# A two-layer decoder on one core: order of ScalarE's and DVE's work beside the even mixer's projections

**Profiler page.** One profiled execution on the slowest core, in us unless ns is written; L12 is line 12 of the kernel. 1 busy time (PEld: TensorE's weight loads), 2 busy tenths in 40 slices (PEclk: granted clock), 3 DMA queues, 4 the chain that ended last, 5 costly groups with the idle time before them and its releaser, 6 DMA issues. The chain is left out here.

```text
span 2149.4 us, 27350 instructions
## 1 busy us (share of the span) xinstructions
PE 2014.3 (94%) x11189; PEld 1618.7 (75%) x11189; DVE 1066.8 (50%) x1706; ACT 896.9 (42%) x1653; POOL 221.3 (10%) x225
## 2 busy tenths in 40 slices
PE   7969989999999989999999999998999989989988
PEld 6658868888888777666888888877787778856567
DVE  4556545434434452565543443455435655455763
ACT  5553234323223553566432322346334442245552
POOL 1011000000000000242000000000000034133440
PEclk9989999999999999999999999999999999999999
DMA  4211112332322222211233232222221156500001
GB/s 139 78 59 41 41 40 89 98 98 98 98 98 79 98 68 86 71 40 40 88 98 98 98 98 98 79 78 75 89 95 43 44 163 169 157 21 21 21 3 67
DMA packets 122481, 169.93 MB, mean 79 GB/s; under 512 B 7482, under 2 KB 83654, under 8 KB 122358
## 3 DMA queue, kind: packets, MB, share of 16 engines
q1 hardware_dynamic: 114502, 150.47, 21.7%
q0 software_dynamic: 5504, 14.58, 2.5%
q10 hardware_dynamic: 2352, 3.15, 0.4%
HBM read 158.22 MB, written 2.10 MB: 75 GB/s over the span
## 5 line engine op out<-in xcount | busy, mean ns | idle before, releaser
L412 DVE TENSOR_TENSOR WL<-RAW,WH 128x1024 fp32r<-128x1024 f32 (+1 forms) x283 | 345.9, 1225 | 397.3 <-ACT WH L482 396.9
L482 ACT CAST WH<-RAW 128x1024 fp32r<-128x1024 f32 (+1 forms) x283 | 293.0, 1038 | 393.2 <-PE PSUM L516 393.1
L516 PE MATMUL PSUM<-XH,WH 128*128 128x512 f32 (+4 forms) x1128 | 423.0, 375 | 7.8 <-DVE XL L412 4.4
L516 PE MATMUL PSUM<-XH,WL 128*128 128x512 f32 (+4 forms) x1128 | 414.3, 367 | 0.0
L516 PE MATMUL PSUM<-XL,WH 128*128 128x512 f32 (+4 forms) x1128 | 414.3, 367 | 0.0
L516 PE MATMUL PSUM<-WH,HP 128*128 128x512 f32 x1024 | 317.9, 390 | 1.9 <-DVE WL L412 1.9
L516 PE MATMUL PSUM<-WH,XH 128*128 128x512 f32 (+1 forms) x608 | 242.5, 399 | 20.2 <-DVE WL L412 13.6
L516 PEld LDWEIGHTS PSUM<-XH,WH 128*128 128x128 f32 (+3 forms) x1128 | 213.4, 189 | 46.9 <-DVE XL L412 4.8
L516 PEld LDWEIGHTS PSUM<-XL,WH 128*128 128x128 f32 (+3 forms) x1128 | 213.3, 189 | 37.1 <-issue 3.4
L516 PEld LDWEIGHTS PSUM<-XH,WL 128*128 128x128 f32 (+3 forms) x1128 | 212.7, 189 | 35.2
L516 PE MATMUL PSUM<-WL,XH 128*128 128x512 f32 (+1 forms) x608 | 235.1, 387 | 0.0
(11 more groups left out here) (236 smaller groups left out, 2497.8 us busy)
## 6 DMA issues: line engine op xcount, KB each, us to landing
RAW<-in_w_mlp_dram SPq DMA_DIRECT2D x64, 1024.0 KB, 5.2
RAW<-in_nsa_w_in_dram SPq DMA_DIRECT2D x14, 1024.0 KB, 5.5
RAW<-in_w_in_e_dram SPq DMA_DIRECT2D x12, 1024.0 KB, 5.2
RAW<-in_w_qkv_o_dram SPq DMA_DIRECT2D x12, 1024.0 KB, 5.1
RAW<-in_gla_w_in_dram SPq DMA_DIRECT2D x12, 1024.0 KB, 5.1
RAW<-in_w_ple_gate_dram SPq DMA_DIRECT2D x8, 1024.0 KB, 5.0
RAW<-in_w_out_e_dram SPq DMA_DIRECT2D x4, 1024.0 KB, 5.0
RAW<-in_w_out_o_dram SPq DMA_DIRECT2D x4, 1024.0 KB, 5.0
```

The source lines that it names most:

```text
L412: return x.do.tensor_tensor(o, a, b, op)
L482: a.do.copy(hi, r).then_inc(*up("w_hi", "w_hi", j))
L516: m = p.do.matmul(o, l, r, start=start and i == 0, stop=stop and i == len(pairs) - 1)
```

**Starting point.**

- median of 3 runs: 2150.85 us (2149.24 to 2150.88)
- the profiled execution, its own time: 2151.18 us
- its span: 2149.4 us
- PE busy: 2014.3 us (94%)
- DVE busy: 1066.8 us (50%)
- ACT busy: 896.9 us (42%)
- POOL busy: 221.3 us (10%)

**Reference program.**

```python
hn = rms_norm(h, ln_mix_e[i])
proj = hn @ w_in_e[i]                        # 512 x 1024 @ 1024 x 3080
a_uv, b_qkv, b_z, b_beta, b_a = jnp.split(proj, split_at, axis=-1)
a_out = gmlp_spatial_gate(jax.nn.gelu(a_uv), gmlp_v_gain[i], gmlp_ws[i], gmlp_bs[i])
b_out = gated_deltanet(b_qkv, b_z, b_beta, b_a, gdn_conv[i], gdn_a_log[i],
                       gdn_dt_bias[i], gdn_out_gain[i])
h = h + jnp.concatenate([a_out, b_out], axis=-1) @ w_out_e[i]

def gated_deltanet(qkv, z, beta_logit, a_logit, conv_w, a_log, dt_bias, out_gain):
    qkv = jax.nn.silu(causal_depthwise_conv(qkv, conv_w))      # four taps
    q, k, v = jnp.split(qkv, 3, axis=-1)
    q = l2_normalize(q.reshape(shp)) * (B_HEAD_DIM ** -0.5)
    k = l2_normalize(k.reshape(shp))
    ...
    o = chunk_gated_delta_rule(q, k, v, g, beta).astype(qkv.dtype)
    o = rms_norm(o, out_gain) * jax.nn.silu(z.reshape(shp))
```

**Modification.** ScalarE's `conv` is split. After the first tap it now halves the weights three projections on at once, and silu follows as a call of its own (`conv_silu`); of the first two projections both silus follow both first taps, and in the step i = 4 silu stands behind the inverse roots and the decays. TensorE sums the keys' squares after the projections i = 8 and 9, no longer 7 and 8. At the mixer's end, the two weight parts that were made together are made apart, on both engines: one before the last heads' results are halved, the other behind them.

```diff
--- before.py
+++ after.py
@@ -1055,8 +1055,8 @@
                     turned(p, ("ws",), lambda b: [(b[:, 128 * g:128 * g + 128], WS[:, g, :]) for g in range(4)])
                 if i in (2, 3):
                     pe_l2(p, 0, (2 * i - 4, 2 * i - 3))
-                elif i in (7, 8):
-                    pe_l2(p, 1, (2 * i - 14, 2 * i - 13))
+                elif i in (8, 9):
+                    pe_l2(p, 1, (2 * i - 16, 2 * i - 15))
                 if i in (8, 9):
                     for g in (2 * i - 16, 2 * i - 15):
                         pe_gate(p, g)
@@ -1230,12 +1230,17 @@
                 a.wait_ge(*ps.full("qkv", j, m))
                 act(a, y, bank("qkv", j, m)[:, :], ACT.Copy, scale=col(R_CV + 36 + 4 * j + m)).then_inc(
                     *up("conv_first", "conv_first", j, m))
+                act_weights(a, first_part["qkv", j, m] + 3)
+
+            def conv_silu(j, m):
+                y = QKV[j][:, m, :, :].rearrange("p n t -> p (n t)")
                 a.wait_ge(*ps.free("qkv", j, m))
                 act(a, y, y, ACT.Silu).then_inc(*up("qkv", "qkv", j, m))
-                act_weights(a, first_part["qkv", j, m] + 3)
 
             conv(0, 0)
             conv(0, 1)
+            conv_silu(0, 0)
+            conv_silu(0, 1)
             j = first_part["ev",]
             act_weights(a, j + 3)
             act_weights(a, j + 4)
@@ -1271,6 +1276,8 @@
                 conv(j, m)
                 if i < 3:
                     act_row(a, "b", 1 + i)
+                if i != 4:
+                    conv_silu(j, m)
                 if i == 1:
                     act_squares(a, 0, range(4))
                 elif i == 3:
@@ -1346,10 +1354,11 @@
                 if n == 1:
                     act_weights(a, first_part["eg", 0] + 4)
             head_square(3)
-            act_weights(a, first_part["eg", 1] + 4)
+            act_weights(a, first_part["eg", 1] + 3)
             head_half(2)
             head_scale(3)
             head_half(3)
+            act_weights(a, first_part["eg", 1] + 4)
             for c in range(2):
                 j = first_part["eo", c]
                 for t in range(4):
@@ -1545,8 +1554,8 @@
                 o = H[:, t, 512 * c:512 * c + 512]
                 v.wait_ge(*ps.full("eg", c, t))
                 tt(v, o, o, bank("eg", c, t)[:, :], ALU.add).then_inc(*ps.read("eg", c, t))
-                if t == 3:
-                    dve_weights(v, first_part["eg", c] + 4)
+                if (c, t) == (0, 3):
+                    dve_weights(v, first_part["eg", 0] + 4)
             adds = [(c, t) for c in range(2) for t in range(4)]
 
             def head_gain(n):
@@ -1585,9 +1594,11 @@
                     head_rest(n - 2)
                 if n:
                     head_gain(n - 1)
+            dve_weights(v, first_part["eg", 1] + 3)
             head_rest(2)
             head_gain(3)
             head_rest(3)
+            dve_weights(v, first_part["eg", 1] + 4)
             for c in range(2):
                 j = first_part["eo", c]
                 for t in range(4):
```

**Forecast.** TensorE was taken to bound the kernel overall, the ScalarE and DVE loop the even mixer's projections. 9.3 + 3.2 + 2 + 2.3 = 16.8 us off 2150.85 gave 2134.0 us, range 2128 to 2143.

**Outcome.**

| | before | after |
|---|---|---|
| median | 2150.86 us | 2124.86 us |
| lowest to highest | 2149.24 to 2151.17 us | 2124.05 to 2125.14 us |
| the profiled execution, its own time | 2151.18 us | 2124.92 us |
| its span | 2149.4 us | 2123.1 us |
| PE busy | 2014.3 us | 2007.9 us |

What follows compares the result with a forecast made beforehand.

Steps and rivals of the forecast that it cites:

- the two large waits: Even mixer's projections: TensorE's 11.27 us for squared keys and 6.72 us for a PSUM bank, 9.3 and 3.2 us gained.
- the front of the stage: First two projections, ahead of the gate's first weights: left out of the forecast, no gain claimed.
- the first wait: TensorE's 11.27 us for squared keys: squares 5.5 us earlier, about 5.5 us of matmuls put in; some 2 left, 9.3 gained.
- The loop: ScalarE and DVE, each projection: halving beside the convolution saves DVE 1.63 us; squares end 5.5 us earlier.
- The second wait: TensorE's 6.72 us for a PSUM bank: 1.9 us of sums behind the last projection, halving off the chain; 3.2 gained.
- some 2: Projections: shorter wait for the betas' rows and fewer matmuls at the lower clock, some 2 us together.
- The end of the mixer: Low halves no longer both ahead of the heads' results; TensorE's wait of 3.80 us shrinks by about 2.3.
- The way to a slower kernel: Silu behind scales and decays delays ScalarE; last gate and next projection wait longer: 2154 us; slower 0.02.

**Why the prediction fell short.**

The direction was right, and so was the mechanism of the two large waits; the sum was not: 16.8 us were forecast and 26.0 us came. Three of its steps failed: it put the front of the stage, the first two projections, at nothing (3.05 us); it left 2 us of the first wait where 0.70 stayed (1.3 us); and it had the clock behind the waits only as a part of 2 us, where it gave 1.9 us behind the two large waits and up to 1.3 us more at the mixer's end.

The main cause of the outcome is the new order of the loop that ScalarE and DVE run for each projection, together with the later sums of the squared keys: TensorE's two waits for this loop shrank from 17.99 to 4.16 us. These 13.8 us are most of the 19.9 us that TensorE stands still less (135.1 to 115.2 us); its same matmuls run 6.4 us shorter besides (2014.3 to 2007.9 us busy), as the clock is at its upper level for longer. The parts of the change nearly add up: alone, the halving ahead of silu took 11.6 us off the time, the later sums 8.9 and the mixer's end 4.9, 25.4 together by the medians and 23.7 by the ratios of the times, each with an interval of 2 to 4 us to either side. Point by point:

- **The loop.** For each projection ScalarE writes the first tap, DVE adds three, ScalarE applies silu and makes the high half of later weights (the halving), DVE the low half. Said: with the halving beside the convolution DVE no longer stands 1.63 us per projection. Right: in the changed trace the low half follows the convolution without idle time. With the halving moved alone the kernel took 2139.19 us against 2150.79.
- **The first wait, 11.27 us for the squared keys.** Forecast to shrink to 2 us, 9.3 won. It shrank to 0.70 us, 10.6 won. The argument's own terms, squares 5.5 us earlier and 5.5 us of matmuls put into the wait, leave 0.3 of the 11.27 us; the 2 us of the sum had no row behind them. Measured, the halving alone shortened the wait by 4.8 us, to 6.50, and the projection put ahead then filled the rest. Both were needed: with the later sums alone TensorE stood 4.50 us for the weights of the projection put ahead.
- **The second wait, 6.72 us for the gates' bank.** Forecast 3.5 us left, 1.9 of the gain by the sums of squares behind the last projection and the rest by the halving off the chain; 3.46 us were left. That the number is met so closely is in part luck. From the end of the last projection to the free bank it is 6.72 us in the kernel before and 6.22 after (132.81 to 139.03 us), so the halving gave 0.5 us, not its 1.03, as ScalarE came later to the last first tap. The sums filled 1.7 us, and the first of the last two gates another 1.0 us, which the forecast did not have: its bank is free sooner in the new order of jobs. The halving alone leaves 5.79 us; the later sums alone leave 7.46 us, more than before.
- **A step was missing: the front of the stage.** The sum began at the betas' rows (small sums that TensorE makes between projections). But the order was also changed in the first two projections, ahead of the gate's first weights. There TensorE waited 2.40 us for the low half, now 0.68, and the first row behind it came 1.1 us too late as well; 3.05 us were won. With these two projections alone reordered the kernel took 2146.78 us against 2149.68. In the trace of before the row's lateness could not be seen as a wait, because TensorE ran at a lower clock (0.56 and 0.59 of full speed from 46 to 50 us) and came to the row no sooner than it was ready; where the clock had stayed at 1.00, the same order showed a wait of 1.13 us.
- **The clock was put in as part of "some 2" together with the betas' rows; it was worth more.** From the first of the betas' rows to the end of the queries' sums 2.06 us were won, 1.74 of them two waits for such rows (0.25 and 1.49 us) that went. The stretch with the two large waits became 15.73 us shorter, 13.8 by the waits; the other 1.9 us are the same matmuls at a mean granted clock of 0.97 for 0.86 (55.24 us busy for 57.22). That it is the clock, and not the waiting, was shown by filling the 11.27 us with 44 useless matmuls: the sums behind began no later, ran at a granted clock of 1.00 for 0.50 (2.4 GHz for 1.2), and the kernel took 2147.76 us against 2150.79, with more work.
- **The end of the mixer.** Said: the wait of 3.80 us shrinks by 2.3. It shrank by 1.43, to 2.37; with another of 0.44 us gone and small steps around the two that is 2.5, nearly as said. Not said: behind the shorter wait the clock is 1.00 for 0.59, 1.3 us more. This gain is not certain: of three profiles with the wait of 2.37 us two kept the upper clock (4.51 us from there to the turn for the MLP) and one fell to 0.72 (5.85 us, as long as the 5.81 before). This part alone brought 2145.9 for 2150.79 us.
- **1.55 us of the traces' difference come from no wait that the change moved.** Behind a wait of 1.41 us at 257 us the profiled execution of before fell to a clock of 0.72, and that of after, behind 1.42 us, stayed at 1.00; see below.
- **The way to a slower kernel,** the silu of one projection (the fifth of the last ten) behind the roots and decays, did not come: with this silu put back the next first tap is no sooner (12.89 us after this projection's for 12.76). The median was then 2124.78 us for 2124.86, from two series whose kernels before differ by 1.2 us (2149.68 and 2150.86), so the times can't tell it; in the traces TensorE's wait behind it is 1.54 us with the silu put back and 0.70 without.

So of the 9.5 us that the two traces show beyond the forecast, 3.05 are the missing front, 1.3 the first wait, some 3.6 the clock and the rows behind the waits that were counted (2.0 in the middle, 1.6 at the end), and 1.55 the clock at 257 us, which differs between executions. With the 1.3 us at the mixer's end, some 2.9 of the 26.3 us between the two traces hang on which clock an execution got behind a short wait.

**What to carry to other kernels.**

When two engines hand a buffer to and fro for a third, look for the work that needs neither's result and put it in the gap of the handshake: here 1.03 us of ScalarE beside 2.31 us of DVE, in every turn. Reordering the consumer as well (one more projection ahead of the wait) pays only if that projection's input is ready; the two changes together won 13.8 us of waits where each alone won about 6. Count every place at which the changed order runs, the first turns too, and price a wait of TensorE by its length and by the slow matmuls behind it (2.3 us behind the wait of 11.27 us here). Shift one engine's work and look at the others' rows too: the low half that ran beside GpSimd's product took 1.93 us for 1.22.

**What was not expected of the hardware.**

The granted clock behind short waits differs between kernels with the same rows there. Busy times and granted clock of 6 us from just before the first matmul behind the same wait of 2.40 us, in the kernel before, then in the one that differs from it only by the sums of the squared keys one projection later:

```profile
46.00:52.00 6.00, 5.83 (x18) 4.70 (x19) 4.30 (x6) 2.52 (x3) 0.00 (x0) 0.72 0.59 178
```

```profile
45.00:51.00 6.00, 5.78 (x24) 4.43 (x24) 4.29 (x6) 2.53 (x3) 0.00 (x0) 1.00 0.58 178
```

18 matmuls or 24 in the same time behind the same wait: 0.72 or 1.00, each in two of the four profiles that have this wait. Behind the wait of 1.41 us at 257 us, in the kernel before and then (1.42 us) in the changed one:

```profile
256.50:262.50 6.00, 5.50 (x20) 4.37 (x20) 0.85 (x2) 1.73 (x5) 0.00 (x0) 0.72 0.00 0
```

```profile
235.70:241.70 6.00, 5.04 (x29) 4.34 (x30) 0.82 (x2) 2.05 (x5) 0.00 (x0) 1.00 0.00 0
```

It is 0.72 in three of the eight profiles (the kernel before, the one with the useless matmuls, the changed one with the fifth silu put back) and 1.00 in the other five. Behind the waits of 3.76 to 3.80 us at the mixer's end it fell in all five profiles that have one (0.50 to 0.59 over 4 us), behind the 2.37 us that replaced them in one of three. The Trainium skill, "TensorE: Matmul & The Clock Gate", section "What's actually happening", has the number of slow matmuls at a kernel's start vary from run to run, since the gate keeps a time of its own. The rows here show a variation of this kind behind waits inside a kernel (20 matmuls or 29 in 6 us); whether it has the same cause no run here shows.

The times show it too. Of 35 executions of the kernel before, 15 had a mean granted clock of 0.973 or 0.974 and took 2150.66 us or more; of the 20 at 0.975 to 0.977, 19 took 2150.16 us or less (the other 2153.26). The profiled one (0.974) is of the first kind, the four of the changed kernel all have 0.981. So a difference of about 1.5 us at one place of two traces, or between two medians of this kernel, may come from the executions that were caught, and is to be checked against a third trace with the same instructions there.
